# The last product tile and the final norm in parts of 384 and 136 columns

### What does this kernel compute?

```python
def rms_norm(x, gain=None):
    x32 = x.astype(jnp.float32)
    y = x32 * lax.rsqrt(jnp.mean(x32 * x32, axis=-1, keepdims=True) + EPS)
    if gain is not None:
        y = y * gain.astype(jnp.float32)
    return y.astype(x.dtype)
...
def swiglu(h, w_gate, w_up, w_down):
    return (jax.nn.silu(h @ w_gate) * (h @ w_up)) @ w_down
...
        x = x + swiglu(rms_norm(x, norm_ffn[i]), w_ffn_gate[i], w_ffn_up[i], w_ffn_down[i])
    return rms_norm(x, norm_final), ...
```

### Which lines change?

The last product tile is computed in parts of 384 and 136 columns, which are now also the norm's parts. `y_sum` is split by source: the sums over `acc` (seven tiles) of both parts, and those over `sq` (tile 7) of the first part, stand inside the matmuls of the second part; only the sums over `sq` of the second part come after them. VectorE's work on the second part (residual sum, square, inversion) is put between the six scalings of the first part.

```diff
@@ -67,9 +67,9 @@
 OO_ORDER = [4, 5, 8, 9, 10, 11, 0, 1, 2, 3, 6, 7, 12, 13, 14, 15]
 
 Y_DVE, Y_POOL, Y_STORES = (0, 1, 2, 3, 4, 7), (5, 6), ((0, 1), (5, 6), (2, 3), (4, 7))
-Y_AFTER = (4, 9)
-
-Y_PARTS = ((0, 2 * P, (0, 1)), (2 * P, T, (2, 3, 4)))
+Y_AFTER = (1, 5, 11, 16)
+
+Y_PARTS = ((0, 3 * P, (0, 1, 2)), (3 * P, T, (3, 4)))
 
 NORM_0_AFTER, GLA_SUM_AFTER, GLA_SPREAD_AFTER = (2, 5), (2, 3, 4, 5), (0, 4)
 
@@ -734,13 +734,13 @@
                 act.wait_ge(s_acc, 8 * 4 + m + 1)
                 act.activation(x[:, m, :], x[:, m, :], ACT.Copy, scale=gain(4, m)).then_inc(s_xg, 1)
             act.wait_ge(s_ms, 5)
-            act.activation(rt[:, 0:2], ax[3][:, 64:66], ACT.Sqrt, bias=eps[:, 0:1]).then_inc(s_rt, 1)
+            act.activation(rt[:, 0:3], ax[3][:, 64:67], ACT.Sqrt, bias=eps[:, 0:1]).then_inc(s_rt, 1)
             act.wait_ge(s_bc, 5)
-            act.activation(rstd[:, 0:2 * P], ax[2][:, 0:2 * P], ACT.Copy).then_inc(s_rstd, 1)
+            act.activation(rstd[:, 0:3 * P], ax[2][:, 0:3 * P], ACT.Copy).then_inc(s_rstd, 1)
             act.wait_ge(s_ms, 6)
-            act.activation(rt[:, 2:5], ax[0][:, 66:69], ACT.Sqrt, bias=eps[:, 0:1]).then_inc(s_rt, 1)
+            act.activation(rt[:, 3:5], ax[0][:, 67:69], ACT.Sqrt, bias=eps[:, 0:1]).then_inc(s_rt, 1)
             act.wait_ge(s_bc, 6)
-            act.activation(rstd[:, 2 * P:NP_], ax[1][:, 2 * P:NP_], ACT.Copy)
+            act.activation(rstd[:, 3 * P:NP_], ax[1][:, 3 * P:NP_], ACT.Copy)
             act.activation(rstd[:, NP_:T], ax[0][:, DEC_AT + P - NS:DEC_AT + P], ACT.Copy).then_inc(s_rstd, 1)
 
 
@@ -1260,23 +1260,38 @@
                         lo(C_OO + n + 2, 1, W_FULL)
             ffn(1)
 
-            def last_squares(part, c0, c1):
-
+            def last_squares(part):
+
+                a, b, _ = Y_PARTS[part]
                 dve.wait_ge(*((s_half, 2 * KT), (s_mm, M_D[1] + KT))[part])
-                dve.tensor_tensor(x[:, KT - 1, c0:c1], ps[(M_D[1] + KT - 1) % 2][:, part, 0:HT], x[:, KT - 1, c0:c1],
+                dve.tensor_tensor(x[:, KT - 1, a:b], ps[(M_D[1] + KT - 1) % 2][:, part, 0:b - a], x[:, KT - 1, a:b],
                                   ALU.add).then_inc(s_x7, 1)
                 dve.wait_ge(s_x7, part + 1)
                 dve.wait_ge(s_acc, 8 * 4 + 7)
-                dve.tensor_tensor(sq[:, c0:c1], x[:, KT - 1, c0:c1], x[:, KT - 1, c0:c1], ALU.mult).then_inc(s_sql, 1)
-
-            for part, (a, b, blocks) in enumerate(Y_PARTS):
-                last_squares(part, HT * part, HT * part + HT)
+                dve.tensor_tensor(sq[:, a:b], x[:, KT - 1, a:b], x[:, KT - 1, a:b], ALU.mult).then_inc(s_sql, 1)
+
+            def last_invert(part):
+                blocks = Y_PARTS[part][2]
                 dve.wait_ge(s_rt, 5 + part)
                 dve.reciprocal(rr[:, blocks[0]:blocks[-1] + 1], rt[:, blocks[0]:blocks[-1] + 1]).then_inc(s_rr, 1)
-                dve.wait_ge(s_rstd, 5 + part)
-                for m in Y_DVE:
-                    dve.scalar_tensor_tensor(out=x[:, m, a:b], in0=x[:, m, a:b], scalar=gain(4, m), in1=rstd[:, a:b],
-                                             op0=ALU.mult, op1=ALU.mult).then_inc(s_y, 1)
+
+            def last_norm(part, m):
+                a, b, _ = Y_PARTS[part]
+                dve.scalar_tensor_tensor(out=x[:, m, a:b], in0=x[:, m, a:b], scalar=gain(4, m), in1=rstd[:, a:b],
+                                         op0=ALU.mult, op1=ALU.mult).then_inc(s_y, 1)
+
+            last_squares(0)
+            last_invert(0)
+            dve.wait_ge(s_rstd, 5)
+            for n, m in enumerate(Y_DVE):
+                last_norm(0, m)
+                if n == 2:
+                    last_squares(1)
+                if n == 4:
+                    last_invert(1)
+            dve.wait_ge(s_rstd, 6)
+            for m in Y_DVE:
+                last_norm(1, m)
 
 
         @block.gpsimd
@@ -1900,17 +1915,16 @@
                             True)
             ffn(1)
 
-            def y_sum(part):
-
+            def y_sum(part, src):
                 bank = ax[(3, 0)[part]]
                 blocks = Y_PARTS[part][2]
-                for src, ready, count in ((acc, s_acc, 8 * 4 + 7), (sq, s_sql, part + 1)):
-                    pe.wait_ge(ready, count)
-                    for i in blocks:
-                        a = BLOCKS[i]
-                        ins = pe.matmul(bank[:, 64 + i:65 + i], src[:, a:a + P], ones[:, 0:1],
-                                        start=(src is acc and i == blocks[0]), stop=(src is sq), skip_group_check=True)
-                ins.then_inc(s_ms, 1)
+                pe.wait_ge(*((s_acc, 8 * 4 + 7) if src is acc else (s_sql, part + 1)))
+                for i in blocks:
+                    a = BLOCKS[i]
+                    ins = pe.matmul(bank[:, 64 + i:65 + i], src[:, a:a + P], ones[:, 0:1],
+                                    start=(src is acc and i == blocks[0]), stop=(src is sq), skip_group_check=True)
+                if src is sq:
+                    ins.then_inc(s_ms, 1)
 
             def y_spread(part):
                 pe.wait_ge(s_rr, 5 + part)
@@ -1921,20 +1935,24 @@
 
             m = M_D[1] + KT - 1
             pe.wait_ge(s_out, m - 1)
-            for t in range(2):
+            for t, (a0, b0, _) in enumerate(Y_PARTS):
                 for n in range(FT):
                     if n % 11 == 0:
                         pe.wait_ge(s_wlo, C_D[1] + N_D - 1 + n // 11)
                     for q, (a, b) in enumerate(((0, 0), (0, 1), (1, 0))):
-                        ins = pe.matmul(ps[m % 2][:, t, 0:HT], weights(n // 11, 0, P)(a, n % 11),
-                                        (hid_hi, hid_lo)[b][:, n, HT * t:HT * t + HT], start=(n == 0 and q == 0),
+                        ins = pe.matmul(ps[m % 2][:, t, 0:b0 - a0], weights(n // 11, 0, P)(a, n % 11),
+                                        (hid_hi, hid_lo)[b][:, n, a0:b0], start=(n == 0 and q == 0),
                                         stop=(n == FT - 1 and q == 2))
                     if t == 1 and n == Y_AFTER[0]:
-                        y_sum(0)
+                        y_sum(0, acc)
                     if t == 1 and n == Y_AFTER[1]:
+                        y_sum(0, sq)
+                    if t == 1 and n == Y_AFTER[2]:
                         y_spread(0)
+                    if t == 1 and n == Y_AFTER[3]:
+                        y_sum(1, acc)
                 ins.then_inc((s_half, s_mm)[t], 1)
-            y_sum(1)
+            y_sum(1, sq)
             y_spread(1)
```

### Where does the old version spend its time?

How to read it: one execution, slowest core, us unless ns; L and a number is a source line. 1 busy time by engine, 2 the same in 40 slices (tenths; PEclk the granted TensorE clock), 3 DMA queues, 4 the chain that set the end, 5 groups by cost and what they waited for, 6 DMA issues and landing times.

```text
span 1459.3 us, 27704 instructions
## 1 busy us (share of the span) xinstructions
PE 1435.6 (98%) x11649; PEld 1411.9 (97%) x11649; DVE 724.8 (50%) x874; ACT 479.5 (33%) x558; POOL 184.2 (13%) x198
## 2 busy tenths in 40 slices
PE   6999999999999999999999999999999999999997
PEld 6999999999999999999999999989999999999997
DVE  5674544444443333475674774885444444442323
ACT  5442333222222122254363462563222222221111
POOL 0011320000000112014023040132300000000221
PEclk9998999999999999999999999999999999999998
DMA  7131222222222223555164272552223222222231
GB/s 263 71 117 41 87 88 87 86 89 103 95 68 80 92 86 127 190 196 194 66 233 152 106 243 88 181 196 87 86 87 100 101 86 86 86 72 94 81 99 59
DMA packets 32493, 166.05 MB, mean 114 GB/s; under 512 B 3920, under 2 KB 6352, under 8 KB 20784
## 3 DMA queue, kind: packets, MB, share of 16 engines
q1 hardware_dynamic: 22048, 127.02, 24.8%
q0 software_dynamic: 10384, 38.16, 7.4%
HBM read 140.58 MB, written 24.59 MB: 113 GB/s over the span
## 4 chain that ended last, share of the span: by engine, by line
PE 96%; DVE 2%; ACT 1%; issue 0%; POOL 0%; DMA 0%; DVEq 0%; SPq 0%; ACTq 0%
PE ps L1421 84%; PE ax L1793 2%; PE ax L1775 1%; PE ax L1802 1%; PE ps L1929 1%; PE ax L1440 1%; PE ps L1518 1%; PE ax L1722 1%; PE ax L1760 0%; PE ax L1447 0%; PE ax L1814 0%; PE ps L1495 0%; DMA x<-in_x 0%; PE ax L1595 0%; DVE sring L1067 0%
## 5 line engine op out<-in xcount | busy, mean ns | idle before, releaser
L1421 PE MATMUL ps<-h_hi,whi 128*128 128x260 f32 x2400 | 487.8, 284 | 0.6 <-DVE eq L767 0.6
L1421 PE MATMUL ps<-h_hi,wlo 128*128 128x260 f32 x2400 | 484.5, 284 | 0.0
L1421 PE MATMUL ps<-h_lo,whi 128*128 128x260 f32 x2400 | 483.5, 283 | 0.0
L1421 PEld LDWEIGHTS ps<-h_hi,whi 128*128 128x128 f32 x2400 | 372.3, 189 | 4.3 <-issue 2.0
L371 ACT ACTIVATE whi<-raw 128x2048 fp32r<-128x2048 f32 (+1 forms) x119 | 210.6, 1770 | 489.3 <-PE ps L1421 481.0
L1421 PEld LDWEIGHTS ps<-h_hi,wlo 128*128 128x128 f32 x2400 | 370.8, 189 | 0.0
L1421 PEld LDWEIGHTS ps<-h_lo,whi 128*128 128x128 f32 x2400 | 370.0, 189 | 0.0
L751 DVE TENSOR_TENSOR wlo<-raw,whi 128x2048 fp32r<-128x2048 f32 (+1 forms) x119 | 254.4, 2138 | 126.5 <-ACT whi L371 126.3
L767 DVE TENSOR_TENSOR t<-ps,rstd 128x520 f32<-128x520 f32 x108 | 75.4, 698 | 272.1 <-PE ps L1421 267.4
L1421 PE MATMUL ps<-hid_hi,whi 128*128 128x260 f32 x660 | 133.2, 283 | 0.0
L1421 PE MATMUL ps<-hid_hi,wlo 128*128 128x260 f32 x660 | 132.7, 282 | 0.0
(11 more groups left out here) (275 smaller groups left out, 1582.6 us busy)
## 6 DMA issues: line engine op xcount, KB each, us to landing
raw<-in_w_f SPq DMA_DIRECT2D x44, 1024.0 KB, 4.8
raw<-in_w_oi SPq DMA_DIRECT2D x24, 1024.0 KB, 4.8
raw<-in_w_d SPq DMA_DIRECT2D x32, 704.0 KB, 4.1
sring<-in_ret_in POOLq DMA_DIRECT2D x32, 512.0 KB, 4.8
out_ret_s<-sring POOLq DMA_DIRECT2D x32, 512.0 KB, 3.2
raw<-in_w_oo SPq DMA_DIRECT2D x8, 1024.0 KB, 4.8
raw<-in_w_e SPq DMA_DIRECT2D x7, 1024.0 KB, 4.8
raw<-in_w_eo SPq DMA_DIRECT2D x4, 1024.0 KB, 5.0
```

What stands on the lines that cost most here:

```text
L1421: ins = pe.matmul(dst[t], lhs(a, kw), rhs[b][:, kx, HT * t:HT * t + HT], start=(first and n == 0 and q == 0), stop=(last and n == len(ks_) ...
```

### What were the times without the change?

| what | value |
|---|---|
| time, median of 3 runs | 1460.82 us (1456.3 to 1460.85) |
| profiled execution: its time | 1460.84 us |
| profiled execution: its span | 1459.3 us |
| TensorE (PE) busy | 1435.6 us, 98% of the span |
| VectorE (DVE) busy | 724.8 us, 50% |
| ScalarE (ACT) busy | 479.5 us, 33% |
| GpSimd (POOL) busy | 184.2 us, 13% |
| share of PE in the chain of work that ended last | 96% |
| granted TensorE clock, mean | 0.994 |

### Faster or slower?

New time over old: 1.0029, so close to no change.

The changed kernel takes 1463.26 us (median of 10 runs, 1460.27 to 1464.93), the kernel before 1460.4 us (median of 10, 1456.3 to 1460.85). The ratio is 1.0029, 95% interval [1.0019, 1.0038]: slower, by 2.9 us between the medians and by 4.2 us by the ratio (2.8 to 5.5 by its interval). The profiled execution took 1463.12 us, its span is 1461.6 us, 2.3 us more than the 1459.3 us before.

The account below looks back on a forecast made before the run. TensorE was taken to bound the kernel up to the last matmul, then a chain through VectorE, TensorE, ScalarE and VectorE to the last store; 3.7 - 2.5 + 0.3 = +1.5 us gave 1462.3 us, range 1458.3 to 1464.8.

Parts of the forecast that it names:

- Narrow matmuls do not pay by their width: Last tile on TensorE: 384-column matmuls 0.173 us each, narrow ones 0.11, a weight-load floor; 15.9 to 18.7 us, +2.8.
- Sums moved into the matmuls: Inside the second part: 16 small sum matmuls in place of 8, 0.1 us each, and one more spread, +0.9 us.
- The chain from the last matmul to the first scaling: Tail: add, square, sums, spread and copy on 136 columns in place of 260 save an estimated 0.75 us.
- Shorter scalings and stores credited with 1.75 us: Tail: second-part scalings go from 3.58 to 2.1 us, 1.45 less; last stores half as large, 0.3 less.
- A hold-up of 0.3 us of VectorE by its first-part scalings: VectorE's first-part scalings, three 384 wide beside GpSimd, may delay the second part's residual sum by 0.3 us.
- The way to slower that the forecast named: GpSimd slows VectorE's first three scalings; second residual sum some 1.7 us late, stores queue, 1465.3 us; slower by over 0.3%: 0.09.

### Why was the prediction right or wrong?

The forecast was 1462.3 us, 1.5 us above before, no change by its bound of 0.3%, in a range of 1458.3 to 1464.8. The time is 1463.26 us and the ratio 1.0029 [1.0019, 1.0038]: inside the range and a small loss, as forecast, but a larger one, 2.3 us between the two profiled executions, 2.9 between the medians and 4.2 by the ratio. The main cause is the uneven split. 66 matmuls of 384 columns and 66 of 136 take 19.0 us where 132 of 260 took 16.0, and with parts of 256 and 264 and all else of the change kept the kernel took 1457.79 us, where the kernel before took 1457.89 on the same chip: ratio 1.0002 [0.9991, 1.0012].

- **Narrow matmuls do not pay by their width: right.** The forecast took 0.173 us for 384 columns and 0.11 us for the narrow ones, from 128-column matmuls elsewhere in the trace, and so +2.8 us. The rows of after give 11.5 us for the 66 wide ones (1430.33 to 1441.85) and 0.11 us between the narrow ones: +3.0. The Trainium skill, page "TensorE: Matmul & The Clock Gate", section "LDWEIGHTS (loading the stationary operand)", gives a load's time as its columns over 1.2 per ns; an estimate from that page is 128 / 1.2 = 107 ns, and the trace's 0.11 us between matmuls that each load new weights agrees.
- **Sums moved into the matmuls: right.** +0.9 forecast, 1.95 - 1.0 = 0.95 measured. Last matmul 3.7 us later by forecast, 3.9 by the chain.
- **The chain from the last matmul to the first scaling: right.** 0.75 us less forecast, 3.43 - 2.72 = 0.71 measured.
- **Shorter scalings and stores credited with 1.75 us: the step that failed.** The forecast let the chain end with the last store. That path did get shorter by about what was credited: from the first scaling of the second part to SyncE's branch behind the last store it is 6.6 us before and 4.8 after, and VectorE's scalings fell by 1.34 us. But it does not set the end, before or after. GpSimd's closing drain does, an instruction at the end of its queue: it ends 6.2 us after GpSimd's last scaling, 1.3 us after SyncE's branch before the change and 2.5 us after it with the change. On that path the shorter part gives back only what GpSimd's own two scalings lose, 1.63 - 0.96 = 0.67 us. With GpSimd's second part given to VectorE, first scaling to end is 4.6 us in place of 7.4 in the changed kernel and 5.9 in place of 8.1 in the kernel before. The chain of waits in the profile ended in VectorE's scalings and did not show this; the 4.5 us from there to the end of the span were put down to the stores.
- **A hold-up of 0.3 us of VectorE by its first-part scalings: not there.** The three beside GpSimd took 3.18 us and ended at 1451.41 us, the last matmul at 1451.43. The way to slower that the forecast named, 1.7 us of such waiting, did not come; the margin was 0.02 us.
- **The sum.** +3.9 by TensorE, -0.7 to the first scaling, -0.7 on GpSimd: +2.5 us. The two profiled executions differ by 2.3, since the tile began 0.3 us earlier in the second. That the forecast missed this by only 1 us is in part luck: the 1.1 us credited too much in the tail were partly made up by the 0.3 us of waiting that did not come.
- **What the forecast did not have: the clock.** In some executions the granted clock falls from 1.00 to 0.50 (1.2 GHz) some 4 us into the part of 136 columns, with no idle time on the engine, and the matmuls then start 0.21 us apart. In the execution of the changed kernel profiled with it TensorE's last matmul came 25.9 us after the start of the tile in place of 20.9, and the time was 1465.03 us. The fall goes with the narrow part: three of four traces with 136 columns have it, and none of the four with 256 to 264. One of these, with parts of 256 and 264 columns, is like those three in having the clock at 1.00 between 120 and 200 us, where the other traces have an earlier fall; it keeps 1.00 to its last matmul. With the second part computed 260 columns wide, 124 of them for nothing, five of twelve runs have a mean clock of 0.998, where none of the changed kernel's 22 runs is above 0.996. Why the fall goes with the narrow matmuls is not shown, nor why one trace of the changed kernel went without it. The same page of the Trainium skill, in its part on the clock gate, calls the low clock the state of an idle engine; here the rows show no idle time in front of the fall (2.00 of 2.00 us busy), so a stretch that a profile shows as busy can still lose the clock.

Left open: what makes the clock fall between 120 and 200 us in some executions, the kernel before among them, whether an execution with that early fall can have the late one too, and whether the changed kernel's lowest times, near 1460.4 us, hold a partial fall at the end; only two of its executions have a trace. How much of the 4.2 us of the ratio the late fall makes, beyond the 2.3 us that the profiled executions show without it, is not measured either. The gain of the interleaving by itself is not settled: with the split kept and the order of before the kernel took 1465.49 us, ratio 1.0048 [1.0034, 1.0062] to 1.0028 [1.0018, 1.0038] with the new order, but that execution's trace has the clock's fall and not the wait that was expected.

### What carries over to other kernels?

Before a product is split unevenly to shorten a tail, take the starts of narrow matmuls from the trace: where each loads new weights, 136 columns cost nearly what 260 do (0.111 and 0.120 us here), and what the wide part adds is not given back. Find the engine that is last at the very end, in the queues' own drains and waits as well as in the chain of work, before a shorter tail is credited. A long stretch of narrow matmuls can also go with a lower clock in some executions, so look at the granted clock of the stretch in more than one execution.

### What did the runs show of the hardware?

- GpSimd's closing drain ended 6.2 to 6.3 us after its last tensor operation in all eight traces, whether that operation ended at 1445.94, 1449.03, 1452.89 or 1455.16 us. VectorE's, in the kernel before, ended with its last scaling, at 1454.8 us. GpSimd's hides behind other work only if GpSimd is done early enough.
- TensorE's granted clock fell from 1.00 to 0.50 near 1442.1 us in three traces, with the engine busy without a break in a part of 136-column matmuls, each with a weight load, that had begun at 1438.1 to 1438.3 us. A fourth trace with that part kept 1.00 through all its 9.6 us, and so did the four traces with 256 to 264 columns. The matmuls' spacing went from 0.11 to 0.21 us.
- GpSimd's scalings slow VectorE's when they run at the same time: in the kernel before, the first two of VectorE's took until 1453.17 us, nearly 2 us, and the last four 1.62 us. With GpSimd idle, the first two took 0.90 us.
